# Projections of a hybrid attention layer dealt anew over the heads

### What does this kernel compute?

```python
h = rms_norm(x, ln_mix_g)
q, k, v, u, gate_logits = split(h @ w_in)
# per head: two softmax maps with relative bias and block-causal mask
a = softmax(q0 k0) - lam * softmax(q1 k1)
o = rms_norm(a @ v, subln_g) * (1 - lambda_init)
y_attn = o @ w_proj_attn
y_pool = (grouped_map(window_mean(u) - u) * scale) @ w_proj_pool
g_attn, g_pool = split(sigmoid(gate_logits))
x = x + (g_attn * y_attn + g_pool * y_pool) @ w_out
h = rms_norm(x, ln_mlp_g)
x = x + square(relu(h @ w_mlp_up)) @ w_mlp_down
return rms_norm(x, ln_final_g)
```

### What was edited?

The plan's text is another order of the same steps. In heads 0 to 2 the filler is the second half of q, all of gp and ga.0 to ga.2; V.2 and V.3 come in heads 3 to 6; pp.0 and pp.1, ga.3, pp.2 and pp.3 follow in head 7, with pp.3 behind AV.7 as the only one. In the start the order of the first V groups and norms differs a little, and the end's parts shift by single steps. The loads of the near bias rows move to other units, and own x from unit 84 to unit 80. Its waits are the same.

```diff
@@ ATTENTION (core of it) @@
-    S.0 w e.lin.map.3 e.S.0 e.tp.map.0 exp.0.1 exp.0.0 l.tp.map.0 K.1.0 e.K.1.0 l.K.1.0 tp.map.1 diff.0 K.1.1 e.tp.map.1 e.K.1.1 w PT.0
-    e.PT.0 lin.q.2 l.PT.0 w l.K.1.1 e.lin.q.2 l.tp.map.1 w w lin.q.3 e.lin.q.3 AV.0 w e.AV.0 sq.0 tp.q.1 S.1 e.S.1 e.tp.q.1 exp.1.1
-    K.2.0 e.K.2.0 exp.1.0 l.tp.q.1 l.K.2.0 K.2.1 diff.1 e.K.2.1 w l.K.2.1 PT.1 e.PT.1 lin.gp.0 w l.PT.1 e.lin.gp.0 lin.gp.1 w w w AV.1
...
-    e.AV.6 sq.6 S.7 lin.ga.1 e.S.7 w exp.7.1 e.lin.ga.1 w exp.7.0 diff.7 w lin.ga.2 e.lin.ga.2 lin.ga.3 w PT.7 w w tp.o.0 e.lin.ga.3
-    e.PT.7 lin.pp.0 l.PT.7 w w e.tp.o.0 w gates.ga e.lin.pp.0 l.tp.o.0 w AV.7 e.AV.7 lin.pp.1 e.lin.pp.1 w lin.pp.2 o_norm.4.7 sq.7
-    e.lin.pp.2
+    S.0 e.lin.map.3 lin.q.2 e.tp.map.0 dots w l.tp.map.0 e.S.0 tp.map.1 lambda exp.0.1 e.tp.map.1 exp.0.0 e.lin.q.2 w K.1.0 w e.K.1.0
+    l.K.1.0 diff.0 w l.tp.map.1 lin.q.3 w e.lin.q.3 K.1.1 tp.q.1 PT.0 e.K.1.1 e.PT.0 e.tp.q.1 l.PT.0 l.tp.q.1 l.K.1.1 w lin.gp.0 w
+    e.lin.gp.0 w lin.gp.1 w S.1 e.S.1 exp.1.1 e.lin.gp.1 AV.0 e.AV.0 exp.1.0 sq.0 K.2.0 w e.K.2.0 w w lin.gp.2 diff.1 K.2.1 lin.gp.3
+    e.lin.gp.2 w w e.K.2.1 PT.1 l.K.2.0 e.PT.1 l.K.2.1 l.PT.1 e.lin.gp.3 w lin.ga.0 w w lin.ga.1 w e.lin.ga.0 AV.1 e.AV.1 S.2
+    e.lin.ga.1 e.S.2 exp.2.1 K.3.0 w exp.2.0 e.K.3.0 l.K.3.0 K.3.1 sq.1 diff.2 lin.ga.2 w w e.K.3.1 e.lin.ga.2 PT.2 e.PT.2 l.PT.2
...
+    V.3.5 e.V.3.5 l.V.3.4 V.3.6 l.V.3.5 e.V.3.6 V.3.7 l.V.3.6 e.V.3.7 l.V.3.7 AV.6 w S.7 lin.pp.0 e.S.7 exp.7.1 w w exp.7.0 e.lin.pp.0
+    w diff.7 lin.pp.1 e.lin.pp.1 w w lin.ga.3 PT.7 e.AV.6 e.lin.ga.3 gates.ga e.PT.7 l.PT.7 w lin.pp.2 w tp.o.0 e.tp.o.0 AV.7 lin.pp.3
+    l.tp.o.0 e.lin.pp.2 sq.6 e.AV.7 w o_norm.4.7 w sq.7
@@ MERGE (its start) @@
-    o_norm.7.8 w w lin.pp.3 w e.lin.pp.3 tp.o.1 e.tp.o.1 l.tp.o.1 w w pre.lin.pa.0 pre.lin.pa.1 w lin.pa.0 w pre.lin.pa.2 pre.lin.pa.3
+    o_norm.7.8 e.lin.pp.3 w w tp.o.1 e.tp.o.1 l.tp.o.1 w w w pre.lin.pa.0 w pre.lin.pa.1 lin.pa.0 w pre.lin.pa.2 pre.lin.pa.3 w w
@@ loads @@
-NEAR_AHEAD = (17, 28, 33, 38, 40, 41, 44, 49)
-OWN_AHEAD = 84
+NEAR_AHEAD = (17, 30, 33, 40, 46, 50, 51, 55)
+OWN_AHEAD = 80
```

More of the change, by code:

```diff
@@ L95 @@
 START = """
[L96 to L99, removed]
@@ L100 @@
-    e.K.0.0 l.d.2 l.K.0.0 e.K.0.1 l.d.3 w w w w lin.u.2 tp.z.0 e.lin.u.2 lin.u.3 lin.q.0 e.tp.z.0 e.lin.u.3 lin.map.0 l.tp.z.0 w w w
-    e.lin.q.0 tp.z.1 lin.q.1 e.lin.map.0 w e.tp.z.1 l.tp.z.1 w w lin.map.1 e.lin.map.1 tp.q.0 e.lin.q.1 lin.map.2 l.K.0.1 e.tp.q.0
-    l.tp.q.0 w e.lin.map.2 dots tp.map.0 w lambda lin.map.3
+    first.x first.w VX.0 h.0 w h.1 VX.1 h.2 w VX.2 h.3 h.4 norm.0 norm.1 rstd.0 w VX.3 h.5 R.0 row.0 VY.0 h.6 VY.1 VY.2 h.7 VX.4 norm.2
+    VX.5 VY.3 VY.4 win w VX.6 norm.3 norm.4 d.0 norm.5 l.d.0 norm.6 VY.5 d.1 l.d.1 V.0.0 w w norm.7 rstd.1 VY.6 VX.7 w e.V.0.0 VY.7
@@ new lines @@
+    V.0.1 V.0.2 V.0.3 e.V.0.1 V.0.4 V.0.5 l.V.0.0 w l.V.0.1 V.0.6 e.V.0.2 e.V.0.3 V.0.7 l.V.0.2 e.V.0.4 l.V.0.3 e.V.0.5 e.V.0.6 e.V.0.7
+    l.V.0.4 l.V.0.5 l.V.0.6 lin.u.0 l.V.0.7 e.lin.u.0 w lin.u.1 w w bias e.bias row.1 R.1 row.2 w R.2 K.0.0 K.0.1 e.lin.u.1 d.2 d.3
+    e.K.0.0 l.d.2 e.K.0.1 lin.u.2 l.d.3 w w e.lin.u.2 tp.z.0 w w w e.tp.z.0 lin.u.3 lin.q.0 lin.map.0 l.tp.z.0 e.lin.u.3 tp.z.1 w
+    lin.map.1 w e.lin.q.0 e.lin.map.0 lin.q.1 w e.tp.z.1 e.lin.map.1 w l.tp.z.1 tp.q.0 l.K.0.0 w lin.map.2 e.lin.q.1 lin.map.3 tp.map.0
@@ L103 @@
+    e.tp.q.0 l.tp.q.0 e.lin.map.2 l.K.0.1
 """
 ATTENTION = """
-    S.0 w e.lin.map.3 e.S.0 e.tp.map.0 exp.0.1 exp.0.0 l.tp.map.0 K.1.0 e.K.1.0 l.K.1.0 tp.map.1 diff.0 K.1.1 e.tp.map.1 e.K.1.1 w PT.0
-    e.PT.0 lin.q.2 l.PT.0 w l.K.1.1 e.lin.q.2 l.tp.map.1 w w lin.q.3 e.lin.q.3 AV.0 w e.AV.0 sq.0 tp.q.1 S.1 e.S.1 e.tp.q.1 exp.1.1
-    K.2.0 e.K.2.0 exp.1.0 l.tp.q.1 l.K.2.0 K.2.1 diff.1 e.K.2.1 w l.K.2.1 PT.1 e.PT.1 lin.gp.0 w l.PT.1 e.lin.gp.0 lin.gp.1 w w w AV.1
-    e.lin.gp.1 S.2 e.AV.1 e.S.2 sq.1 exp.2.1 K.3.0 e.K.3.0 K.3.1 l.K.3.0 exp.2.0 diff.2 w e.K.3.1 PT.2 e.PT.2 l.PT.2 l.K.3.1 V.2.0
@@ L109 @@
[L109 to L112, removed]
@@ L113 @@
-    e.K.6.1 PT.5 w e.PT.5 l.PT.5 l.K.6.0 w lin.gp.2 e.lin.gp.2 w lin.gp.3 e.lin.gp.3 w l.K.6.1 V.3.2 AV.5 e.V.3.2 l.V.3.2 V.3.3 e.V.3.3
-    e.AV.5 S.6 e.S.6 exp.6.1 K.7.0 exp.6.0 l.V.3.3 e.K.7.0 lin.ga.0 sq.5 gates.gp diff.6 w w w e.lin.ga.0 l.K.7.0 K.7.1 w e.K.7.1 PT.6
-    e.PT.6 l.PT.6 l.K.7.1 V.3.4 e.V.3.4 l.V.3.4 o_norm.0.4 V.3.5 e.V.3.5 V.3.6 l.V.3.5 e.V.3.6 l.V.3.6 V.3.7 w e.V.3.7 AV.6 l.V.3.7 w
-    e.AV.6 sq.6 S.7 lin.ga.1 e.S.7 w exp.7.1 e.lin.ga.1 w exp.7.0 diff.7 w lin.ga.2 e.lin.ga.2 lin.ga.3 w PT.7 w w tp.o.0 e.lin.ga.3
@@ new lines @@
+    e.lin.gp.2 w w e.K.2.1 PT.1 l.K.2.0 e.PT.1 l.K.2.1 l.PT.1 e.lin.gp.3 w lin.ga.0 w w lin.ga.1 w e.lin.ga.0 AV.1 e.AV.1 S.2
+    e.lin.ga.1 e.S.2 exp.2.1 K.3.0 w exp.2.0 e.K.3.0 l.K.3.0 K.3.1 sq.1 diff.2 lin.ga.2 w w e.K.3.1 e.lin.ga.2 PT.2 e.PT.2 l.PT.2
+    gates.gp l.K.3.1 AV.2 S.3 e.AV.2 w K.4.0 sq.2 e.S.3 exp.3.1 e.K.4.0 l.K.4.0 w exp.3.0 w V.2.0 e.V.2.0 l.V.2.0 diff.3 K.4.1 e.K.4.1
+    PT.3 e.PT.3 l.K.4.1 l.PT.3 V.2.1 S.4 V.2.2 e.V.2.1 l.V.2.1 e.V.2.2 V.2.3 e.V.2.3 AV.3 l.V.2.2 e.AV.3 e.S.4 l.V.2.3 w K.5.0 sq.3
@@ new lines @@
+    e.K.5.0 l.K.5.0 exp.4.1 exp.4.0 V.2.4 e.V.2.4 diff.4 l.V.2.4 K.5.1 e.K.5.1 l.K.5.1 V.2.5 e.V.2.5 l.V.2.5 PT.4 e.PT.4 l.PT.4 V.2.6
+    V.2.7 e.V.2.6 S.5 e.V.2.7 l.V.2.6 AV.4 l.V.2.7 K.6.0 e.S.5 exp.5.1 w exp.5.0 e.AV.4 sq.4 e.K.6.0 w V.3.0 diff.5 w K.6.1 e.V.3.0
+    l.K.6.0 l.V.3.0 e.K.6.1 l.K.6.1 PT.5 V.3.1 S.6 e.PT.5 l.PT.5 e.V.3.1 V.3.2 e.V.3.2 l.V.3.1 l.V.3.2 e.S.6 AV.5 e.AV.5 exp.6.1 w
+    K.7.0 exp.6.0 sq.5 diff.6 e.K.7.0 l.K.7.0 V.3.3 e.V.3.3 K.7.1 l.V.3.3 e.K.7.1 l.K.7.1 PT.6 o_norm.0.4 V.3.4 e.V.3.4 e.PT.6 l.PT.6
@@ L119 @@
+    V.3.5 e.V.3.5 l.V.3.4 V.3.6 l.V.3.5 e.V.3.6 V.3.7 l.V.3.6 e.V.3.7 l.V.3.7 AV.6 w S.7 lin.pp.0 e.S.7 exp.7.1 w w exp.7.0 e.lin.pp.0
+    w diff.7 lin.pp.1 e.lin.pp.1 w w lin.ga.3 PT.7 e.AV.6 e.lin.ga.3 gates.ga e.PT.7 l.PT.7 w lin.pp.2 w tp.o.0 e.tp.o.0 AV.7 lin.pp.3
+    l.tp.o.0 e.lin.pp.2 sq.6 e.AV.7 w o_norm.4.7 w sq.7
 """
 MERGE = """
-    o_norm.7.8 w w lin.pp.3 w e.lin.pp.3 tp.o.1 e.tp.o.1 l.tp.o.1 w w pre.lin.pa.0 pre.lin.pa.1 w lin.pa.0 w pre.lin.pa.2 pre.lin.pa.3
-    w w e.lin.pa.0 lin.pa.1 e.lin.pa.1 lin.pa.2 w e.lin.pa.2 tp.m.0 w lin.pa.3 e.tp.m.0 l.tp.m.0 pre.lin.out.0 e.lin.pa.3 w w tp.m.1
@@ L123 @@
-    pre.lin.out.1 pre.lin.out.2 e.tp.m.1 l.tp.m.1 w lin.out.0 lin.out.1 w w e.lin.out.0 e.lin.out.1 tp.h2.0 w w e.tp.h2.0 l.tp.h2.0
-    lin.out.2 lin.out.3 w w e.lin.out.2 e.lin.out.3
+    o_norm.7.8 e.lin.pp.3 w w tp.o.1 e.tp.o.1 l.tp.o.1 w w w pre.lin.pa.0 w pre.lin.pa.1 lin.pa.0 w pre.lin.pa.2 pre.lin.pa.3 w w
+    e.lin.pa.0 lin.pa.1 lin.pa.2 e.lin.pa.1 w tp.m.0 w lin.pa.3 e.lin.pa.2 e.tp.m.0 l.tp.m.0 pre.lin.out.0 e.lin.pa.3 w w tp.m.1
+    pre.lin.out.1 w pre.lin.out.2 e.tp.m.1 l.tp.m.1 w lin.out.0 lin.out.1 w lin.out.2 tp.h2.0 e.lin.out.0 e.lin.out.1 w w e.tp.h2.0
@@ L125 @@
+    l.tp.h2.0 lin.out.3 w w e.lin.out.2
 """
 MLP = """
[L127 to L130, removed]
@@ L131 @@
-    down.5 w tp.hid.7 e.tp.hid.7 l.tp.hid.7 w w down.6 down.7
+    pre.up.0 e.lin.out.3 w w w tp.h2.1 e.tp.h2.1 l.tp.h2.1 pre.up.1 rms2 w w pre.up.2 w w up.0 w e.up.0 w up.1 e.up.1 w w w up.2
+    tp.hid.0 e.tp.hid.0 tp.hid.1 w l.tp.hid.0 e.up.2 w up.3 e.tp.hid.1 down.0 w w e.up.3 w l.tp.hid.1 w w w w w w w up.4 w tp.hid.2 w
+    e.up.4 w w w down.1 e.tp.hid.2 l.tp.hid.2 w w w up.5 w w e.up.5 tp.hid.3 w e.tp.hid.3 down.2 tp.hid.4 l.tp.hid.3 w w e.tp.hid.4
+    l.tp.hid.4 w w up.6 w tp.hid.5 w w up.7 e.up.6 w e.tp.hid.5 e.up.7 w l.tp.hid.5 w w w down.3 w down.4 w tp.hid.6 w e.tp.hid.6 w w
@@ L132 @@
+    l.tp.hid.6 down.5 w tp.hid.7 w w e.tp.hid.7 w down.6 down.7 l.tp.hid.7 w
 """
```

### What does the profiler show before the change?

How to read it: one execution, slowest core, us unless ns; L and a number is a source line. 1 busy time by engine, 2 the same in 40 slices (tenths; PEclk the granted TensorE clock), 3 DMA queues, 4 the chain that set the end, 5 groups by cost and what they waited for, 6 DMA issues and landing times.

```text
span 421.5 us, 6232 instructions; the slowest of 8 cores (418.9 to 421.5 us)
## 1 busy us (share of the span) xinstructions
PE 401.8 (95%) x2416; PEld 351.7 (83%) x2416; DVE 301.0 (71%) x417; ACT 254.6 (60%) x369; POOL 3.0 (1%) x11
## 2 busy tenths in 40 slices
PE   3999999999999999999999999999978999999994
PEld 2878888978989897989989889998977788888883
DVE  2568898997868445444367356799986889796983
ACT  3575772883727323333245364899656899696862
POOL 1000001000000000000000000000000000000000
PEclk9999999999999999999999999999999999999998
DMA  6999865890808011101306821699999999999941
GB/s 174 324 336 336 260 201 149 260 292 15 248 10 236 25 52 62 62 0 51 112 0 203 257 102 50 189 288 318 344 323 337 307 329 346 331 308 266 339 169 50
DMA packets 25869, 84.96 MB, mean 202 GB/s; under 512 B 3408, under 2 KB 5072, under 8 KB 25840
## 3 DMA queue, kind: packets, MB, share of 16 engines
q1 hardware_dynamic: 25568, 84.45, 63.6%
q0 software_dynamic: 128, 0.10, 0.2%
q10 hardware_dynamic: 144, 0.01, 0.0%
HBM read 83.98 MB, written 0.57 MB: 201 GB/s over the span
## 4 chain that ended last, share of the span: by engine, by line
PE 76%; DMA 8%; DVE 6%; ACT 5%; issue 2%; SPq 2%; ACTq 0%; DVEq 0%
PE lin_ps L1184 21%; PE lin_ps L1173 11%; PE s_ps L1290 9%; PE lin_ps L1210 8%; DMA x_own<-in_x 5%; PE s_ps L1267 5%; PE lin_ps L1267 4%; DMA x_tok<-in_x 3%; PE s_ps L1114 3%; PE s_ps L1231 3%; DVE w_lo L850 3%; PE tp_ps L1254 2%; PE lin_ps L1114 2%; ACT w_hi L703 1%; PE s_ps L1080 1%
## 5 line engine op out<-in xcount | busy, mean ns | idle before, releaser
L850 DVE TENSOR_TENSOR w_lo<-w_raw,w_hi 128x1024 fp32r<-128x1024 f32 (+1 forms) x74 | 87.6, 1214 | 26.7 <-ACT w_hi L703 26.4
L703 ACT ACTIVATE w_hi<-w_raw 128x1024 fp32r<-128x1024 f32 (+1 forms) x74 | 75.1, 1050 | 14.8 <-PE lin_ps L1184 6.7
L1184 PE MATMUL lin_ps<-h_lo,w_hi 128*128 128x512 f32 x128 | 50.9, 398 | 0.0
L1184 PE MATMUL lin_ps<-h_hi,w_lo 128*128 128x512 f32 x128 | 50.0, 390 | 0.0
L1184 PE MATMUL lin_ps<-h_hi,w_hi 128*128 128x512 f32 x128 | 49.9, 390 | 0.0
L1173 PE MATMUL lin_ps<-w_lo,h_hi 128*128 128x256 f32 x128 | 37.0, 289 | 0.0
L1173 PE MATMUL lin_ps<-w_hi,h_hi 128*128 128x256 f32 x128 | 36.2, 283 | 0.0
L1173 PE MATMUL lin_ps<-w_hi,h_lo 128*128 128x256 f32 x128 | 36.2, 283 | 0.0
L765 ACT ACTIVATE k_hi<-k_raw 128x512 fp32r<-128x512 f32 x16 | 10.1, 630 | 39.9 <-DVE k_raw L945 39.9
L1184 PEld LDWEIGHTS lin_ps<-h_lo,w_hi 128*128 128x128 f32 x128 | 24.0, 188 | 6.9 <-issue 1.4
L1184 PEld LDWEIGHTS lin_ps<-h_hi,w_lo 128*128 128x128 f32 x128 | 24.0, 188 | 5.1
(11 more groups left out here) (329 smaller groups left out, 1021.2 us busy)
## 6 DMA issues: line engine op xcount, KB each, us to landing
w_raw<-in_weights SPq DMA_DIRECT2D x78, 512.0 KB, 6.5
w_raw_val<-in_weights SPq DMA_DIRECT2D x16, 512.0 KB, 18.5
w_raw_map<-in_weights SPq DMA_DIRECT2D x13, 512.0 KB, 19.0
w_raw_own<-in_weights SPq DMA_DIRECT2D x9, 512.0 KB, 19.3
x_tok<-in_x SPq DMA_DIRECT2D x8, 512.0 KB, 18.6
x_raw<-in_x_t SPq DMA_DIRECT2D x7, 512.0 KB, 13.7
w_raw_end<-in_weights SPq DMA_DIRECT2D x6, 512.0 KB, 19.0
scale_bc<-in_weights SPq DMA_DIRECT2D x3, 512.0 KB, 18.8
```

The costliest lines, as they stand in the source:

```text
L703: act.activation(unit(u, 0)[:, c], raw_unit(u)[:, c], ACT.Copy).then_inc(w_hi_ready, 1)
L850: dve.tensor_tensor(unit(u, 1)[:, c], raw_unit(u)[:, c], f32(unit(u, 0))[:, c], ALU.subtract).then_inc(w_lo_ready, 1)
L1184: ins = pe.matmul(lin_bank(item), unit(units[0], w)[:, cols(k, P)], h_t[x][:, k, cols(half, HALF)], start=(k, w, x) == (0, 0, 1), stop=(k, ...
```

### How fast was the old version?

| | us |
|---|---|
| median of 3 runs | 423.9 (423.67 to 470.99) |
| profiled execution, its own time | 423.25 |
| its span on the slowest core | 421.5 (418.9 to 421.5 over the cores) |
| TensorE matmul busy | 401.8 (95%) |
| VectorE busy | 301.0 (71%) |
| ScalarE busy | 254.6 (60%) |
| moved by DMA | 84.96 MB, mean 202 GB/s |

### What was expected?

TensorE, busy 401.8 of 421.5 us, was taken as the bound. Ending the x_mid wait returns 2 to 2.5 us, thinner norm cover and smoother stretch about cancel: 423.9 - 2.3 = 421.6 us, range 418.5 to 425.5.

### Did it help?

Run time went up by 1.3%.

The changed kernel takes 429.65 us (median; 429.16 to 430.07) against 423.78 us: 1.32% slower, ratio 1.0132 with a 95% interval of 1.0114 to 1.015. Forecast were 421.6 us, with 418.5 to 425.5 as range; the measured time lies above it.

What follows compares the result with a forecast made beforehand.

Steps and rivals of the forecast that it cites:

- Only TensorE's idle time can be won: Whole kernel: TensorE is busy 401.8 of 421.5 us and keeps the same matmuls, so only its idle time can shrink.
- The load of own x: Before x_mid: issued at unit 80, it lands about 6.4 us sooner, near 311; TensorE gets 2 to 2.5 us back.
- "Nothing lost" in the dealing: Heads to last scores: S.7 comes near 272 instead of 266.6 us, as many units consumed, nothing lost in the saturated transfers.
- One projection instead of three behind AV.7 costs up to 1 us: After AV.7: one pooled projection (2.9 us) instead of three covers the last head's norm, costing up to 1 us.
- Heads 0 to 2 have room for the splits: Heads 0 to 2, some 27 us each: 8 or 9 splits of 1.21 us fit, about 20 us of VectorE's work.
- The smoother stretch from 280 to 300 us: At 280 to 300 us, TensorE idle 1.1 us: gives back about what the norm's thinner cover costs, up to 1 us.
- The MLP and the stream: MLP: four units take TensorE 5.45 us, their transfers 6.5, so the stream bounds how much of an earlier start survives.
- The strongest way to the other side: Slots opening only after the last gate or AV.5 start the saturated stream 3 us later; MLP's end starves: 426 us.

### Why was the prediction wrong?

The main cause: the change took two gate projections, 5.76 us of TensorE's work, out of the stretch from the last head's scores to the first up projection and put them in heads 1 and 2. They were needed there as cover. From the last scores to the last transposes of o, the path runs through ScalarE and VectorE (bias, exponential, difference, copies of the transposed map, norm, with roundings and splits of weights between them). Its last step, the last scaling of o (line 1037 of VectorE, core 7, before and after), hardly moved:

```profile
290.70 0.35 DVE L1037 SCALAR_TENSOR_TENSOR o_tok<-o_tok,o_std,pack 128x128 f32<-128x128 f32 x1
```

```profile
297.01 0.35 DVE L1037 SCALAR_TENSOR_TENSOR o_tok<-o_tok,o_std,pack 128x128 f32<-128x128 f32 x1
```

It ended 24.4 us after the start of the last scores before (291.05 - 266.63) and 23.6 us after it with the change (297.36 - 273.78); the eight cores agree within 0.03 us in both. Before, TensorE had work until 25.3 us and never waited for it; with the change its work ended at 20.7 us, and it waited 3.0. Or by busy time: 25.4 us of work in 25.6 before, 20.2 in 24.0 afterwards. Of the 5.76 us paid in the heads, only 0.9 came back by the end, measured against the kernel before with own x loaded earlier (141.5 us from the last scores to the last down projection, 140.6 with the change): 1.6 us were won up to the last transposes of o, and 0.7 lost again behind them. That is 4.8 us of loss. (Against the kernel before as it was, 143.6 us on its slowest core, the stretch is 3.0 us shorter, but 2.1 of these are the earlier load of own x.) A hole of 1.1 us in head 2 comes on top.

The run that shows it: with the two projections behind the last scores again, the merge and MLP in their old order and the holes of that edit closed, but the other early gates and the earlier load of own x kept, the kernel took 423.47 us, 1.0019 of the kernel before (0.9985 to 1.0053), instead of 1.0132. This run undoes the order of the merge with the two projections, so it does not part them; the traces do in part, for 4.2 of the 4.8 us arise ahead of the last transposes of o, before the merge begins (5.76 - 1.6), and only the 0.7 us behind them can be the merge's. With the start's old order and another cover in head 2, but the changed end of attention, it still took 429.47. The kernel before with nothing but the earlier load of own x took 421.59 us (0.9966), so some 2 us stay with the other early gates and the changed start; 1.3 of them are one wait in the heads.

Point by point:

- **Only TensorE's idle time can be won.** That held. The step missing was its other half: the same matmuls in another place can also make idle time. From the last scores to the first up projection TensorE was idle for 5.7 us before (65.61 - 59.91) and for 8.5 after (62.78 - 54.25).
- **The load of own x.** Right in its effect: four transfers fewer ahead of it, it landed 15.2 us after its issue instead of 20.5, at 309.7 us where 311 was forecast, and TensorE's wait for x_mid went. Wrong in one reading: its issue at 296.58 us was taken for the end of the last pooled projection, but that ended at 292 us, and the load stood behind units that waited for their slots. So moving it ahead also issued it sooner, at 292.4 us when nothing else was changed. Alone it made the kernel 0.34% faster (421.59 us, ratio 0.9966), 1.4 us by the ratio where 2.3 were forecast; only the slowest cores had waited 2.5.
- **"Nothing lost" in the dealing.** This is the step that failed: the filler's new places were counted at no cost. It was judged by transfers and by units consumed, and there nothing was lost. It never asked what the chain of the last head needs beside it. The last scores (S.7), forecast for 272 us, came at 273.8, 7.2 us later than before, and the forecast tacitly took it that all behind them would shrink by as much as had moved ahead; 0.9 us of 5.76 did, and that is 4.8 us of the loss.
- **One projection instead of three behind AV.7 costs up to 1 us.** The right place, the wrong size: TensorE waits 3.0 us for the last transposes. The last head's norm takes some 3.7 us from its output to its last scaling (293.64 to 297.36 us), and one projection of 2.9 us also has to cover AV.7's own copies. Moving the norm ahead of two splits did not shorten the wait (2.9 us) and made the kernel slower still (432.06 us). That does not show it to be pure latency: in the changed kernel ScalarE was busy for 5.44 and VectorE for 5.43 of the last 5.5 us before these transposes, and the square of the last head waited on ScalarE from 293.64 to 295.44 us, behind a table load of 1.28 us, the other roots and a rounding. The variant took the rounding away but put the table load into the chain. With the table load ahead and neither rounding nor split between, the chain would be some 1.3 us, an estimate from the durations in the changed kernel's trace (square 0.39, root 0.29, reciprocal 0.16, scaling 0.35 and the gaps); no run tried that order.
- **Heads 0 to 2 have room for the splits.** VectorE did have room (14.6 us of 20 in 100 to 120). But head 2 had AV.2 directly behind PT.2, with nothing to hide the copies of the transposed map: 1.1 us. Closing such a hole with the next head's filler opened one there (2.0 us at the transposes of head 3, or 1.3 there and 0.8 at a K projection). The slack of an engine over 20 us says nothing on the two points in each head where TensorE must wait.
- **The smoother stretch from 280 to 300 us.** It went the other way, from 1.1 to 3.85 us idle.
- **The MLP and the stream.** The strongest way to the other side had the sign, but not the cause: no unit came late. From 340 us on ScalarE of core 7 waited for transfers for 2.9 us before, and not at all with the change. The MLP took 77.8 us after and 78.0 before, although it began 4.3 us later on core 7, and TensorE was busy in all of it (77.79 of 77.79 us).

Behind the last transposes of o, VectorE sets the pace. Two splits of 1.2 us put behind the norm moved its work back by 2.2 us. With four splits cut from 1024 to 64 columns (that kernel leaves out the rest of their low parts), the two that stand behind the transposes made the stretch 1.9 us shorter, and the two that stand ahead of them 0.1. So the same split is nearly free before 297 us and costs nearly in full behind it. The Trainium skill, in "Perfetto Trace Analysis", section "Optimization Strategy", says that a kernel can have several regimes with another most-contended engine in each, and that interleaving regimes may help. The trace agrees as to the regimes: VectorE is busy for 8.57 us of 20 in 200 to 220, where TensorE is busy for all 20, and for 19.65 in 300 to 320, where TensorE is busy for 18.22. But the change took away what was cover for a chain, and moved TensorE's work, not VectorE's, out of the full regime: VectorE's work from the last scores to the first up projection only fell from 58.05 to 56.11 us.

How this adds up to the measured 5.9 us differs by core. Core 7 lost 4.1 us, the slowest cores of the two profiled executions 6.8. As a mean of the eight cores the span grew by 5.7 us: the first scores (S.0) began 1.1 us later, from there to the last scores it took 6.9 us more (5.76 of moved work and the hole), and from there to the last down projection 2.4 us less. The 1.1 us are not settled: the first product began between 6.3 and 9.0 us after the change and between 6.6 and 9.5 before it, and the changed start was never run alone.

### What carries over to other kernels?

Before moving filler from one stretch to another, find for each what ends it: where a chain through other engines does, the filler there is free up to that chain's length, and taking it away only bares the chain. If those engines are full of other work between the chain's steps, as ScalarE and VectorE are here, that order is worth a look first. Here the question "how much TensorE work stands beside the 24 us from the last scores to the last scaling of o" would have shown it, as would the same question at each PT and AV. An experiment that moves filler tears holes too, so compare segments between fixed marks as well as the totals.

### What did the runs show of the chip?

A short hole can cost twice, for the granted clock falls behind it. The windows of core 6 of the changed kernel in steps of 5 us (span, busy us of TensorE, its weight loads, VectorE, ScalarE and GpSimd, granted clock, DMA share, GB/s):

```profile
290.00:295.00 5.00, 5.00 (x45) 5.00 (x45) 4.34 (x7) 5.00 (x10) 0.00 (x0) 1.00 1.02 315
295.00:300.00 5.00, 2.03 (x16) 1.82 (x15) 4.93 (x13) 4.94 (x9) 0.00 (x0) 0.85 1.01 319
300.00:305.00 5.00, 5.00 (x26) 5.00 (x25) 5.00 (x6) 4.49 (x6) 0.00 (x0) 0.50 1.00 351
305.00:310.00 5.00, 5.00 (x42) 5.00 (x42) 4.81 (x5) 3.27 (x4) 0.00 (x0) 0.97 0.98 324
```

In the 5 us in which TensorE works for 2.03 us the granted clock begins to fall (0.85), and in the next 5 us it is 0.50, the lower of the two levels (1.2 GHz of 2.4), and TensorE does 26 matmuls instead of 42 to 45. With the same hole of about 3 us the cores 5 and 6 fell and the six others did not. The price depends on how long the clock stays low and on who has the pace. Low for 6.8 us (298.5 to 305.3), it cost 0.4 us on core 6 here, where VectorE was busy for 6.76 of these 6.8 us (140.96 us from the last scores to the last down projection, against 140.57), but 3 us in the heads, where TensorE sets the pace (181.2 us from the first to the last scores against 178.2, with the two gate projections back behind the last scores and 1.9 us bare in head 2). Low for 3.4 us, it cost nothing on core 5 here, 1.1 us with the four splits cut, and 1.5 us in the heads on another core of that run with the two projections back (179.7 against 178.2). The Trainium skill's "TensorE: Matmul & The Clock Gate" says in its Part 1, on the clock gate, that the throttled state is the default and that activity releases it. The trace agrees: the clock fell in or behind idle time and came back while TensorE worked.
